# Lifting the limits on early weight splitting in the first attention, and copying the rotated key on VectorE

### Which function is being tuned?

```python
proj = rms_norm(h, attn_norm) @ w_in
c_q, c_kv, k_rope, dq, dk, dv, sq, sk, sv = split(proj)
# mla, 6 heads: keys are 64 columns of a head and 32 rotated columns that all heads share
q = rms_norm(c_q) @ w_qb ; kv = rms_norm(c_kv) @ w_kvb
k_rot = rotate(k_rope, cos, sin)
logits = q_nope @ k_nope.T + q_rot @ k_rot.T        # softmax, then @ v
y = concat(mla, differential attention, sliding-window attention)
h = h + y @ w_out
h = h + (silu(hn @ w_gate) * (hn @ w_up)) @ w_down
```

### What was edited?

The limits are taken out: the one from group 3 to group 6 (`in1_kr`) and those of output parts 0 and 1. Jobs closed there now allow splits four pieces ahead, as elsewhere. The copy of the rotated key to the rows 64 to 96 of `kT`, for six heads, moves from ScalarE to VectorE, right behind the rotation. No arithmetic changes.

```diff
             def out1_part(part, nh, amid=None):
                 js = OUT_PARTS[part]
-                limit[0] = f"out1_{nh}.{js[-1]}" if part < 2 else None
                 for t in range(TT):
                     opened(f"o1{part}_{nh}_{t}")
...
-                limit[0] = None
...
-            def limited(name):
-                limit[0] = name
...
-                           3: [lambda: limited("in1_kr"), lambda: features("kr"), lambda: latent_heads([0, 1])],
+                           3: [lambda: features("kr"), lambda: latent_heads([0, 1])],
...
-                           6: [lambda: limited(None), latent_values, mixed_dif],
+                           6: [latent_values, mixed_dif],
...
-            def rotated_key():
-                act.wait_ge(sem("key_rotated"), 1)
-                src = one["rot"].rearrange("p (a n) -> p a n", a=4)[64:96, 0, :]
-                signal(A(kT[64:96, :, :], src.unsqueeze(1).to_broadcast([32, MH, ALL]), ACT.Copy), "krot")
...
-                               3: lambda: (latent_heads(0, 1), rotated_key()),
+                               3: lambda: latent_heads(0, 1),
...
-                signal(V_.tensor_tensor(rot[64:96, 0, :], rot[64:96, 0, :], rot[64:96, 1, :], ALU.add), "key_rotated")
+                link(V_.tensor_tensor(rot[64:96, 0, :], rot[64:96, 0, :], rot[64:96, 1, :], ALU.add))
+                signal(V_.tensor_copy(kT[64:96, :, :], rot[64:96, 0, :].unsqueeze(1).to_broadcast([32, MH, ALL])), "krot")
```

### Where does the old version spend its time?

How to read it: one execution, slowest core, us unless ns; L and a number is a source line. 1 busy time by engine, 2 the same in 40 slices (tenths; PEclk the granted TensorE clock), 3 DMA queues, 4 the chain that set the end, 5 groups by cost and what they waited for, 6 DMA issues and landing times. The chain is left out here.

```text
span 958.1 us, 17494 instructions
## 1 busy us (share of the span) xinstructions
PE 916.5 (96%) x6858; PEld 819.8 (86%) x6858; DVE 629.8 (66%) x1338; ACT 465.9 (49%) x925; POOL 157.2 (16%) x111
## 2 busy tenths in 40 slices
PE   4999899999999999799999999999999999999998
PEld 1988687999999989689888888998888789999996
DVE  4557776657556577697997988445866665445543
ACT  5554565545445464265333674354453464454451
POOL 2000000000000006002955315000000023233221
PEclk9999999999999999899999999999999999999999
DMA  8540244465556544635532102012546546555551
GB/s 303 176 138 23 89 132 132 155 220 169 183 185 223 164 144 132 220 120 188 198 112 89 45 14 89 3 47 89 195 157 204 168 154 211 186 176 177 189 185 44
DMA packets 38678, 139.61 MB, mean 146 GB/s; under 512 B 4330, under 2 KB 4586, under 8 KB 38596
## 3 DMA queue, kind: packets, MB, share of 16 engines
q1 hardware_dynamic: 37184, 134.17, 42.4%
q10 hardware_dynamic: 884, 2.49, 0.8%
q0 software_dynamic: 528, 1.84, 0.6%
HBM read 137.39 MB, written 1.08 MB: 145 GB/s over the span
## 5 line engine op out<-in xcount | busy, mean ns | idle before, releaser
L1811 DVE TENSOR_TENSOR parts<-raw,parts 128x1024 fp32r<-128x1024 f32 (+2 forms) x225 | 287.1, 1312 | 139.8 <-ACT parts L1299 136.2
L1299 ACT ACTIVATE parts<-raw 128x1024 fp32r<-128x1024 f32 (+2 forms) x225 | 228.2, 1050 | 127.4 <-PE psum L531 103.4
L529 PE MATMUL psum<-hT,parts 128*128 128x256 f32 (+1 forms) x928 | 264.1, 285 | 2.3 <-DVE hT L1828 2.0
L530 PE MATMUL psum<-hT,parts 128*128 128x256 f32 (+1 forms) x928 | 262.7, 283 | 0.0
L531 PE MATMUL psum<-hT,parts 128*128 128x256 f32 (+1 forms) x928 | 261.0, 281 | 0.0
L529 PEld LDWEIGHTS psum<-hT,parts 128*128 128x128 f32 x928 | 175.0, 189 | 5.6 <-DVE hT L1828 2.9
L531 PEld LDWEIGHTS psum<-hT,parts 128*128 128x128 f32 x928 | 176.2, 190 | 0.0
L530 PEld LDWEIGHTS psum<-hT,parts 128*128 128x128 f32 x928 | 175.3, 189 | 0.6
L529 PE MATMUL psum<-parts,arena_r 128*128 128x512 f32 x344 | 135.0, 392 | 0.9 <-DVE arena_r L1826 0.7
L531 PE MATMUL psum<-parts,arena_r 128*128 128x512 f32 x344 | 133.9, 389 | 0.0
L530 PE MATMUL psum<-parts,arena_r 128*128 128x512 f32 x344 | 133.9, 389 | 0.0
(11 more groups left out here) (324 smaller groups left out, 1195.5 us busy)
## 6 DMA issues: line engine op xcount, KB each, us to landing
raw<-weights SPq DMA_DIRECT2D x247, 512.0 KB, 4.2
raw<-weights SPq DMA_DIRECT2D x4, 384.0 KB, 6.7
X<-x SPq DMA_DIRECT2D x2, 512.0 KB, 6.3
out<-X SPq DMA_DIRECT2D x2, 512.0 KB, 2.6
arena<-lines POOLq DMA_DIRECT2D x1, 768.0 KB, 9.1
cbuf<-consts ACTq DMA_DIRECT2D x1, 561.0 KB, 5.2
arena<-lines POOLq DMA_DIRECT2D x1, 544.0 KB, 6.9
arena<-params ACTq DMA_DIRECT2D x1, 512.0 KB, 9.2
```

The lines of the kernel that those rows point to most:

```text
L529: mm(ps, a, c, start=start, stop=False)
L530: mm(ps, a, d, start=False, stop=False)
L1299: signal(A(split_slot(name)[0], whole_piece, ACT.Copy), "first_parts")
L1811: signal(V_.tensor_tensor(second, whole_piece, first.bitcast(F32), ALU.subtract), "split_vector")
```

### How long did it take before?

| What | Before |
|---|---|
| Time, median of 3 | 959.33 us (959.18 to 959.9) |
| Profiled execution | 959.9 us, span 958.1 us |
| TensorE matmul busy | 916.5 us (96%) |
| VectorE busy | 629.8 us (66%) |
| ScalarE busy | 465.9 us (49%) |
| GpSimd busy | 157.2 us (16%) |
| Granted TensorE clock, mean | 0.993 |
| L1811, split on VectorE, 128x1024 | 225 times, mean 1312 ns |
| L1299, split on ScalarE, 128x1024 | 225 times, mean 1050 ns |
| L1965, VectorE TENSOR_SCALAR within SBUF, 128x1024 | once, 753 ns |

### What happened to the run time?

Change in run time: +0.69%.

The changed kernel takes 966.25 us (965.47 to 967.21, four runs) against 959.25 us for the kernel before beside it: a ratio of 1.0069, 95% interval 1.0054 to 1.0086, so 0.7% slower and 7.0 us. The profiled execution took 964.68 us, with a span of 962.9 us.

The account below looks back on a forecast made before the run. TensorE, busy 96% of the span, was taken to bound the kernel, so changed waits move the end: 2.3 - 1.0 + 3.0 = 4.3 us, less 0.7 us for slack, giving 962.9 us, range 959.3 to 965.8 us.

Parts of the forecast that it names:

- The copy on VectorE: First attention, rotated key: its copy of 1.56 us on ScalarE goes to VectorE, put at 1.1 us there.
- The earlier split of the first output piece: VectorE splits out1_0.0 before using the key's product, 1.23 us more; ScalarE's split at 110.94 us goes, minus 1.0 us.
- Where the two reach TensorE: At the query rotation TensorE waits for at 105.79 us, already 0.88 us late; the whole 2.3 us was charged.
- Their sum: Rotated key: 2.3 us lost by copy and earlier split on VectorE, minus 1.0 us from ScalarE's split gone.
- The additions behind the splits: Groups 7 and 8: VectorE splits before adding products to X, so the normalization at 127.72 us comes about 3.0 us later.
- A row read wrongly: The normalization at 127.72 us was taken as one for which TensorE already waits 0.5 us.
- Slack to give something back: Later slack may take back a little of the 4.3 us; 0.7 us subtracted.

### Why was the prediction wrong?

**In short.** 962.9 us was forecast, with 959.3 to 965.8 us as the range; measured were 966.25 us, 7.0 us more than before where 3.6 us were expected. The direction was right, the size was not. The main cause of the slowdown is the removal of the limits on the output products: with only these taken out of the kernel before, the attention ends 4.6 us later. (Lateness here is the shift: how much later than in the kernel before ScalarE begins the exponentials of a group, counted from those of group 4.) VectorE then splits weight pieces before it adds finished products to X, and TensorE stops for 3.06 us, since its next output product needs the PSUM bank whose content is still to be added. The remaining 2.3 us of the 6.9 us lost by the end of the attention come from the key part, which is the copy of the rotated key on VectorE and the limit from group 3 to group 6 taken out. The step that failed is that the prediction added up waits and had no term for the products behind them, which run at a lower clock: some 2.3 us of the 3.3 us by which it fell short of the 6.9 us.

**The copy on VectorE: right in size.** It was put at 1.1 us and took 1.00 us; alone it moved the rest of the attention by 1.0 us and the kernel to a ratio of 1.0015 (1.0005 to 1.0024).

**The earlier split of the first output piece: right in size.** Forecast were 1.2 us lost and 1.0 us back. With only this limit out, group 6 began 1.4 us late and group 8 only 0.4 us, and the time did not change measurably (ratio 1.0003, 0.9992 to 1.0013).

**Where the two reach TensorE: not where it was said.** The prediction let VectorE's delay reach TensorE at a wait of 0.88 us that was already there at 105.79 us. TensorE stopped 13 us earlier, at 92.92 us, where it had not waited before: the query product of the third latent head needs the PSUM bank of the first head's, which VectorE's rotation frees. The old wait shrank to 0.42 us.

**Their sum: too small.** 2.3 - 1.0 = 1.3 us was forecast for the key part; 2.3 us were measured, of which the two parts alone make 1.5 us. Alone, the copy makes TensorE wait 0.88 us and the split 0.99 us, at a granted clock of 1.00. Together they make it wait 2.03 us at 92.92 us, and the clock is 0.76 between 90 and 95 us and 0.90 in the next 5 us: four products take 2.04 us instead of 1.13 us. The prediction added waits as if TensorE came out of them at full speed. No run held the clock up at this wait, so these 0.8 us are argued.

**The additions behind the splits: the order right, the path wrong, the size by luck.** The prediction charged 3.0 us, 1.3 us for group 7 and 1.7 us for group 8, at the late normalization that the transposes of group 9 wait for. TensorE stopped earlier, before the output product of group 8, for a bank, and its first product came 3.3 us later than the key part alone would have put it. When TensorE was kept busy with throwaway products during the stop, the wait that was left was for the addition to X, and the output limits cost 3.1 us in all (5.4 - 2.3). That this is near 3.0 us is luck. All of it comes from group 7: with the limit of group 7 put back in the changed kernel, the stop went and 2.9 us of the shift with it. With the limit of group 8 put back instead, nothing was gained (a shift of 7.0 us). The 1.6 us that the late additions of group 8 cost show only where the stop is gone. There TensorE does wait, for 0.55 us, for the late normalization at the transposes of group 9.

**A row read wrongly.** The prediction has TensorE wait 0.5 us already for the normalization at 127.72 us. That wait stands at 146.28 us, behind a later normalization; at the transposes of group 9 the kernel before had none:

```profile
128.56 0.82 PE L751 MATMUL psum<-cbuf,arena 128*128 128x128 f32 x6
...
146.28 0.88 PE L751 MATMUL psum<-cbuf,arena 128*128 128x128 f32 x6 [0.45 <-DVE arena L1928]
```

**The missing term: the clock after the stop.** In the changed kernel the granted clock was 0.68 between 125 and 130 us, between the levels of 1.2 GHz (0.5) and 2.4 GHz (1.0), after TensorE had been idle from about 122.4 us to 125.5 us. The first products behind the stop start 0.23 us apart, those from 127.09 us on 0.43 us. Keeping TensorE busy in the stop brought the clock to full and gave back 1.5 us (a shift of 5.4 us instead of 6.9 us), though the real products started no earlier. The Trainium skill, "TensorE: Matmul & The Clock Gate", section "HAM oscillation — how this bites in real kernels", tells of a kernel whose waits between bursts of matmuls put the array back to half its rate, so that the work behind each wait pays too. The trace agrees with that by the 0.43 us against 0.23 us; the waits of that example are for data from memory, those here for a bank.

**Slack to give something back: too much.** 0.7 us were taken off for it. One wait, before the output product of group 10, shrank from 0.68 to 0.38 us and gave back 0.3 us; from there to the end of the attention the shift stays at 6.9 us.

**The sum with what was measured:** 1.5 us for the two key parts alone, 0.8 us of slow clock when both act, 3.1 us for the stop, 1.5 us of slow clock behind it: 6.9 us at the end of the attention. The forecast had 4.3 - 0.7 = 3.6 us in place of the 4.6 us of waits, and nothing in place of the 2.3 us of clock. The whole kernel came out 7.0 us slower (5.2 to 8.2 us by the interval). Behind 390 us the two profiled executions drift by 1 to 2 us against each other, in part with the low clock near 395 and 500 us, and differ by 4.8 us in the end. So the close agreement of 6.9 and 7.0 us is partly luck, and what follows the attention stays open.

### What carries over to other kernels?

A helper that does background work before every wait decides the order on its engine: when its allowance is widened, look for short operations that free a PSUM bank and now stand behind it, and count in bank order who needs that bank. On a TensorE that is busy 96% of the time, price new waits like the two here, of 2.0 and 3.1 us, with the slow products behind them (0.8 and 1.5 us), and price two small delays together: here each alone left the clock at full at that place, and both together did not. The length of a wait does not decide it alone. Around the wait of 0.88 us for the query rotation, between 105 and 110 us, it was 1.00 in the kernel before and 0.66 with the output limits alone taken out, with the same instructions ahead of it. Follow a shift along marks inside the kernel and not by the whole time alone: three kernels here (the output limits alone taken out, and the changed kernel with the limit of group 7 or of group 8 put back) lost 3.3 us at a place 350 us away that the edit did not touch.

### What was not expected of the hardware?

- Waits that add up can cost more than their sum. Copy and split alone shifted group 6 by 1.0 and 1.4 us, both together by 3.2 us, with a granted clock of 0.76 in the stretch only in the second case. That the clock is the reason was not tested by itself at this place.
- A low clock where TensorE is not the limit is free: with the copy alone, six products took 3.92 us instead of 2.29 us at a clock of 0.79, and the next group began on time (7.0 us after the one before, as in the kernel before). In the kernel before TensorE waited 1.53 us behind them for ScalarE.
- VectorE operations can be held up for the length of a GpSimd one: 128x4 in 2.33 us against 0.17 us, ending within 0.03 us of GpSimd's TENSOR_TENSOR of 2.38 us, which began 0.08 us before it. No run moved one of the two engines alone. The Trainium skill, "SBUF — State Buffer", section "SBUF: two separate sides", says that the port pair which the two engines share is "an **exclusive lock**, not a bandwidth split", taken for a whole instruction by the one that starts first; for VectorE it names the two-port modes and operations with two SBUF inputs. The common ends in this trace agree; whether the 128x4 operation runs in such a mode is not visible in it.
